# Hybrid attention block: the block search moved to block ends, transposes moved at stage entries and before the output, last rows in quarters

**Profiler page.** The page is one execution under the profiler, slowest core; times in us unless marked ns, Lnnn a source line. Parts: engine busy times, 40 slices in busy tenths (PEclk is TensorE's granted clock), DMA queues, the critical chain, the costliest instruction groups (busy, mean ns, idle before and its releaser), DMA issues.

```text
span 1333.0 us, 28931 instructions; the slowest of 8 cores (1320.3 to 1333.0 us)
## 1 busy us (share of the span) xinstructions
PE 1253.7 (94%) x8854; PEld 680.9 (51%) x8854; DVE 619.6 (46%) x1603; ACT 600.8 (45%) x1104; POOL 232.0 (17%) x562
## 2 busy tenths in 40 slices
PE   2699999889999999898999999999999999999997
PEld 1345556545556556565655544545544444444443
DVE  1525544465644435664342355766633332434333
ACT  2646521256656566676666413536622231112121
POOL 0000000133312212432120102636500010000000
PEclk9899999999999999999999999999999999999998
DMA  7938172700020003001200213003050794343422
GB/s 162 236 114 209 45 128 50 149 12 20 13 52 11 14 9 63 18 16 29 48 2 1 53 29 75 11 4 66 2 127 1 114 144 153 154 162 127 167 118 95
DMA packets 37583, 99.96 MB, mean 75 GB/s; under 512 B 12480, under 2 KB 27200, under 8 KB 27584
## 3 DMA queue, kind: packets, MB, share of 16 engines
q0 software_dynamic: 10992, 36.93, 16.4%
q1 hardware_dynamic: 26448, 61.19, 13.5%
HBM read 118.26 MB, written 16.78 MB: 101 GB/s over the span
## 4 chain that ended last, share of the span: by engine, by line
PE 87%; DVE 5%; DMA 4%; issue 2%; ACT 1%; DVEq 0%; SPq 0%; POOL 0%; ACTq 0%; POOLq 0%
PE bk L873 29%; PE pvt L1058 17%; PE sc L873 16%; PE pvt L959 7%; PE sc L933 6%; PE sc L936 3%; PE bk L883 3%; DMA KV<-x 2%; DMA R<-w_big 1%; PE pvt L1003 1%; PE pvt L898 1%; PE pvt L985 1%; DVE U L1309 1%; DVE QYA L1309 1%; PE pvt L855 1%
## 5 line engine op out<-in xcount | busy, mean ns | idle before, releaser
L873 PE MATMUL bk<-R,HT 128*128 128x512 bf16 (+1 forms) x1952 | 517.4, 368 | 8.9 <-DMA R<-w_big 6.3
L1162 ACT ACTIVATE px<-sc 128x512 bf16<-128x512 f32 (+4 forms) x576 | 284.3, 499 | 160.2 <-PE sc L936 71.4
L873 PEld LDWEIGHTS bk<-R,HT 128*128 128x128 bf16 x1952 | 180.8, 98 | 161.4 <-issue 30.0
L873 PE MATMUL sc<-R,HT 128*128 128x512 bf16 x864 | 198.3, 384 | 0.0
L959 PE MATMUL pvt<-KV,px 128*128 128x129 bf16 x1648 | 185.2, 223 | 4.4 <-DVE U L1289 2.0
L933 PE MATMUL sc<-QYA,KV 128*128 128x512 bf16 (+3 forms) x544 | 180.7, 332 | 2.1 <-ACT px L1162 1.4
L959 PEld LDWEIGHTS pvt<-KV,px 128*128 128x128 bf16 x1648 | 132.0, 99 | 94.5 <-issue 15.1
L873 PEld LDWEIGHTS sc<-R,HT 128*128 128x128 bf16 x864 | 83.4, 99 | 92.5 <-issue 4.5
L829 POOL TENSOR_SCALAR_AFFINE_SELECT px<-px 128x128 bf16<-128x128 bf16 x256 | 78.1, 308 | 238.5 <-ACT px L1162 234.7
L1214 DVE TENSOR_TENSOR ta<-bk,rt 128x512 f32<-128x512 f32 (+2 forms) x80 | 44.7, 558 | 113.8 <-PE bk L873 106.8
L1058 PE MATMUL pvt<-HT,QYA 128*128 128x512 bf16 x384 | 90.7, 379 | 0.0
(11 more groups left out here) (157 smaller groups left out, 1446.6 us busy)
## 6 DMA issues: line engine op xcount, KB each, us to landing
R<-w_big POOLq DMA_DIRECT2D x20, 1024.0 KB, 13.6
KV<-x SPq DMA_DIRECT2D x19, 1024.0 KB, 7.1
R<-x SPq DMA_DIRECT2D x8, 1024.0 KB, 4.8
out<-KV SPq DMA_DIRECT2D x8, 1024.0 KB, 3.9
out<-R SPq DMA_DIRECT2D x8, 1024.0 KB, 3.8
rt<-ropeA SPq DMA_DIRECT2D x64, 96.0 KB, 2.2
HT<-w_out POOLq DMA_DIRECT2D x6, 1024.0 KB, 12.5
QYA<-x SPq DMA_DIRECT2D x5, 1024.0 KB, 6.6
```

Source lines behind the costliest of these rows:

```text
L873: i = e.matmul(p.BK[b.bank][:, 0:b.w], lhsT=p.HT[:, kc, b.tt * 128:(b.tt + 1) * 128], rhs=w_[:, kc, :], start=(kc == 0), stop=(kc == 15))
L1162: e.activation(out=p.PX[s.f % NPX][0:rows, s.lo:s.hi], in_=p.BK[s.f % 2][0:rows, s.lo:s.hi], func=ACTF.Exp, scale=1.0 / math.sqrt(128.0)). ...
```

**Timings so far.**

| | before |
|---|---|
| median of 3 runs | 1334.36 us (1330.1 to 1334.91) |
| the profiled execution | 1334.05 us |
| its span on the slowest core, core 6 | 1333.0 us (all cores 1320.3 to 1333.0) |
| granted TensorE clock, core 6 | 0.983 |
| TensorE busy | 1253.7 us, 94% of the span |
| VectorE busy | 619.6 us, 46% |
| ScalarE busy | 600.8 us, 45% |
| GpSimd busy | 232.0 us, 17% |
| chain that ended last, share on TensorE | 87% |

**Reference program.**

```python
h = _rmsnorm(x, norm_g[l])
proj = h @ w_in[l]
...
o_cmp, p_cmp = _compressed_attention(qa, kc, vc)
sel_idx = _select_blocks(p_cmp, S)          # 16 of 32 blocks of 64 keys, per query
o_sel = _selected_attention(qa, _rope(ksa), vsa, sel_idx)
o_win = _banded_attention(qa, _rope(kwa), vwa, 512)
o_a = gates[..., 0:1] * o_cmp + gates[..., 1:2] * o_sel + gates[..., 2:3] * o_win
y_a = o_a.reshape(B, S, WIDTH_A) * jax.nn.silu(za)
o_b = _banded_attention(qb, _rope(kb), vb, 128, sink=sinks)
y_b = o_b.reshape(B, S, WIDTH_B) * jax.nn.silu(zb)
x = x + jnp.concatenate([y_a, y_b], axis=-1) @ w_out[l]
...
return _rmsnorm(x, final_g)
```

**Modification.** A search that is due is put behind the end of the next dense block, or after 8 steps where none ends by then (4 before). At the entry of each attention stage the two transposes left over are no longer both put behind the first block: one stands in its middle. In the first two steps of the second attention stage, six more dense matmuls each are issued ahead of the values. The last two transposes stand behind the first and the second output block, not before them. For the last row tile the sum of squares, the scaling and the store are each cut into four pieces of 512 columns; the four sums of squares are added by one more VectorE instruction.

```diff
--- before.py
+++ after.py
@@ -160,7 +160,7 @@
         b.bid, b.tt, b.bank, b.w, b.own = bid, tt, bank, WIDTH[bid], own
 
         b.prev = self.bank_of.get(bank)
-        b.kt0 = b.prev.j + 1 if b.prev is not None and b.prev.own else self.turned_in.get(bank, 0)
+        b.kt0 = max(b.prev.j + 1 if b.prev is not None and b.prev.own else 0, self.turned_in.get(bank, 0))
         b.nbt0 = self.nbt_in.get(bank, 0)
         self.bank_of[bank] = b
         b.n, b.j, b.r, b.kd0, b.rd0 = c["n"], c["j"], c["r"], c["kd"], c["rd"]
@@ -381,13 +381,16 @@
             seg = dict(last=last, todo=list(blocks), before=before, done=0, credit=0.0,
                        rate=16.0 * (len(blocks) - (i == 0)) / (last - first + 1))
             if i == 0:
-                piece(16)
+
+                piece(8)
+                o.add("kt", o.held.pop(0))
+                piece(8)
                 o.turn()
                 o.add(head, [o.bank_of[0], o.bank_of[1]])
                 seg["credit"] = 0.0
         if f0 + i in TOPK_AT:
             search = TOPK_AT[f0 + i]
-            found = i + 4
+            found = i + 8
         if search is not None and i == found:
             o.add("topk", search)
             search = None
@@ -399,6 +402,8 @@
             o.add("s", steps[i])
         if seg is not None:
             seg["credit"] += seg["rate"]
+        if i < la and head == "attn_b":
+            piece(6)
         if i >= la:
             s = steps[i - la]
             if seg is not None and seg["credit"] >= 1:
@@ -484,13 +489,18 @@
         o.dense(ZB1, t)
         if t in (4, 8, 12):
             o.add("load", "wo%d" % (t // 4 - 1))
-    o.turn()
+
+    for m, b in enumerate(o.held):
+        o.add("out", m)
+        o.add("kt", b)
     return o
 
 
 ORDER = plan_order()
 BLOCKS = ORDER.blocks
 NB = len(BLOCKS)
+
+NKT = sum(1 for _it in ORDER.items if _it[0] == "kt")
 
 
 def blk_of(bid, tt):
@@ -595,6 +605,7 @@
     p.RSTD = sb("rstd", [128, NT], F32)
     p.SS = sb("ss", [128, NT], F32)
     p.SS2 = sb("ss2", [128, NT], F32)
+    p.SSQ = sb("ssq", [128, 4], F32)
     p.RS2 = sb("rs2", [128, NT], F32)
     p.EPS_T = sb("eps_t", [128, 1], F32)
     p.ESINK = sb("esink", [128, 16], F32)
@@ -648,6 +659,7 @@
     p.dve_pm, p.dve_kr, p.dve_gate = sem("dve_pm"), sem("dve_kr"), sem("dve_gate")
     p.dve_fin, p.dve_pvfree, p.dve_selc, p.dve_nb = sem("dve_fin"), sem("dve_pvfree"), sem("dve_selc"), sem("dve_nb")
     p.dve_add, p.dve_y, p.dve_rs2 = sem("dve_add"), sem("dve_y"), sem("dve_rs2")
+    p.act_sq4, p.dve_s4 = sem("act_sq4"), sem("dve_s4")
 
     p.pool_m, p.pool_pos, p.pool_one, p.pool_selb = sem("pool_m"), sem("pool_pos"), sem("pool_one"), sem("pool_selb")
     return p
@@ -723,11 +735,15 @@
         if tt >= 3:
             e.wait_ge(p.dve_y, tt - 2)
             e.dma_start(out=ov[tt - 3], in_=p.XO[(tt - 3) % 4]).then_inc(p.d_out[(tt - 3) % 4], 16)
-    for tt in range(NT - 3, NT):
+    for tt in range(NT - 3, NT - 1):
         e.wait_ge(p.dve_y, tt + 1)
         e.dma_start(out=ov[tt], in_=p.XO[tt % 4]).then_inc(p.d_out[tt % 4], 16)
     for i in range(4):
-        e.wait_ge(p.d_out[i], 16 * (NT // 4))
+        c = slice(512 * i, 512 * i + 512)
+        e.wait_ge(p.dve_y, NT + i)
+        e.dma_start(out=ov[NT - 1][:, c], in_=p.XO[(NT - 1) % 4][:, c]).then_inc(p.d_out[(NT - 1) % 4], 16)
+    for i in range(4):
+        e.wait_ge(p.d_out[i], 16 * (NT // 4 + (3 if i == (NT - 1) % 4 else 0)))
 
 
 def pool_program(p):
@@ -844,7 +860,6 @@
 def pe_program(p):
     e = p.nc.tensor
     e.wait_ge(p.d_c1, 32)
-    n_kt = 0
 
     def prep(t):
         e.wait_ge(p.act_hb, t + 1)
@@ -1005,15 +1020,37 @@
                     clear = False
         i.then_inc(p.pe_pv, 1)
 
+    def output(m):
+
+        tt, blk = m // 4, (3, 0, 1, 2)[m % 4]
+        if m == 0:
+            e.wait_ge(p.dve_pvfree, NU)
+            e.wait_ge(p.act_kt, NKT - 2)
+        if tt == NT - 2 and blk == 3:
+            e.wait_ge(p.act_kt, NKT)
+        if tt == 0:
+            if blk == 3:
+                e.wait_ge(p.d_w[R1], 32 * 7)
+            else:
+                e.wait_ge(p.d_wo[blk], 32)
+        if m >= 4:
+            e.wait_ge(p.dve_add, m - 3)
+        for c in range(16):
+            y = p.QYA[:, c, :] if c < 8 else p.QB[c // 4 - 2][:, c % 4, :]
+            i = e.matmul(p.BK[3 + m % 4][:, 0:512], lhsT=y[:, tt * 128:(tt + 1) * 128],
+                         rhs=p.WO[blk][:, c, :], start=(c == 0), stop=(c == 15))
+        i.then_inc(p.pe_o, 1)
+
     for it in ORDER.items:
         kind = it[0]
         if kind == "prep":
             prep(it[1])
+        elif kind == "out":
+            output(it[1])
         elif kind == "mm":
             matmuls(it[1], it[2], it[3])
         elif kind == "kt":
             turn(it[1])
-            n_kt += 1
         elif kind == "hid":
             hidden(it[1])
         elif kind == "cout":
@@ -1040,25 +1077,8 @@
                 values_b(it[1])
         elif kind == "nbt":
             left_out(it[1], it[2], it[3])
-
-    e.wait_ge(p.dve_pvfree, NU)
-    m = 0
-    for tt in range(NT):
-        e.wait_ge(p.act_kt, n_kt if tt == NT - 1 else n_kt - 1)
-        for blk in (3, 0, 1, 2):
-            if tt == 0:
-                if blk == 3:
-                    e.wait_ge(p.d_w[R1], 32 * 7)
-                else:
-                    e.wait_ge(p.d_wo[blk], 32)
-            if m >= 4:
-                e.wait_ge(p.dve_add, m - 3)
-            for c in range(16):
-                y = p.QYA[:, c, :] if c < 8 else p.QB[c // 4 - 2][:, c % 4, :]
-                i = e.matmul(p.BK[3 + m % 4][:, 0:512], lhsT=y[:, tt * 128:(tt + 1) * 128],
-                             rhs=p.WO[blk][:, c, :], start=(c == 0), stop=(c == 15))
-            i.then_inc(p.pe_o, 1)
-            m += 1
+    for m in range(2, 4 * NT):
+        output(m)
 
 
 def act_program(p):
@@ -1172,14 +1192,26 @@
             e.wait_ge(p.pool_selb, 1)
             e.copy(out=p.SELB[0:32, Q_SEL[u.Q], :], in_=p.BKb[it[2]][0:32, 0:512]).then_inc(p.act_selb, 1)
     for tt in range(NT):
-        e.wait_ge(p.dve_add, 4 * tt + 4)
-        if tt >= 1:
-            e.wait_ge(p.act_s2, 2 * tt)
-        e.activation(out=p.JUNK, in_=p.XO[tt % 4], func=ACTF.Square, accum_out=p.SS2[:, tt:tt + 1]
-                     ).then_inc(p.act_s2, 1)
-        e.wait_ge(p.act_s2, 2 * tt + 1)
-        e.activation(out=p.SS2[:, tt:tt + 1], in_=p.SS2[:, tt:tt + 1], func=ACTF.Sqrt, scale=1.0 / D,
-                     bias=p.EPS_T[:, 0:1]).then_inc(p.act_s2, 1)
+        if tt == NT - 1:
+
+            for i, blk in enumerate((3, 0, 1, 2)):
+                c = slice(blk * 512, (blk + 1) * 512)
+                e.wait_ge(p.dve_add, 4 * tt + i + 1)
+                if i == 0:
+                    e.wait_ge(p.act_s2, 2 * tt)
+                e.activation(out=p.JUNK[:, c], in_=p.XO[tt % 4][:, c], func=ACTF.Square, accum_out=p.SSQ[:, i:i + 1]
+                             ).then_inc(p.act_sq4, 1)
+            e.wait_ge(p.dve_s4, 1)
+        else:
+            e.wait_ge(p.dve_add, 4 * tt + 4)
+            if tt >= 1:
+                e.wait_ge(p.act_s2, 2 * tt)
+            e.activation(out=p.JUNK, in_=p.XO[tt % 4], func=ACTF.Square, accum_out=p.SS2[:, tt:tt + 1]
+                         ).then_inc(p.act_s2, 1)
+            e.wait_ge(p.act_s2, 2 * tt + 1)
+        i = e.activation(out=p.SS2[:, tt:tt + 1], in_=p.SS2[:, tt:tt + 1], func=ACTF.Sqrt, scale=1.0 / D,
+                         bias=p.EPS_T[:, 0:1])
+        i.then_inc(p.act_s2, 1)
 
 
 def dve_program(p):
@@ -1410,12 +1442,22 @@
             e.tensor_tensor(out=xs[:, blk * 512:(blk + 1) * 512], in0=p.BK[3 + m % 4][:, 0:512],
                             in1=xs[:, blk * 512:(blk + 1) * 512], op=ALU.add).then_inc(p.dve_add, 1)
             m += 1
-        e.wait_ge(p.act_s2, 2 * tt + 2)
+        if tt == NT - 1:
+            e.wait_ge(p.act_sq4, 4)
+            e.tensor_reduce(out=p.SS2[:, tt:tt + 1], in_=p.SSQ[:], op=ALU.add, axis=mybir.AxisListType.X
+                            ).then_inc(p.dve_s4, 1)
+        e.wait_ge(p.act_s2, 2 * tt + (1 if tt == NT - 1 else 2))
         e.reciprocal(out=p.RS2[:, tt:tt + 1], in_=p.SS2[:, tt:tt + 1]).then_inc(p.dve_rs2, 1)
         e.wait_ge(p.dve_rs2, tt + 1)
         if tt == 0:
             e.wait_ge(p.d_fg, 16)
         xs3 = xs.rearrange("p (k c) -> p k c", k=16)
+        if tt == NT - 1:
+            for i in range(4):
+                c = slice(4 * i, 4 * i + 4)
+                e.scalar_tensor_tensor(out=xs3[:, c, :], in0=xs3[:, c, :], scalar=p.RS2[:, tt:tt + 1], in1=p.FG[:, c, :],
+                                       op0=ALU.mult, op1=ALU.mult).then_inc(p.dve_y, 1)
+            break
         e.scalar_tensor_tensor(out=xs3, in0=xs3, scalar=p.RS2[:, tt:tt + 1], in1=p.FG, op0=ALU.mult, op1=ALU.mult
                                ).then_inc(p.dve_y, 1)
```

**Estimate beforehand.** TensorE, busy 94% of the span and working in order, was taken to bound the kernel; 6 + 2.5 + 1.5 + 2 = 12 us, less about 1 us coming back, gave 1323.5 us, range 1317 to 1330 us.

**Effect.** New time over old: 0.9908, so faster.

The changed kernel took 1320.26 us (median of 4, 1319.24 to 1321.26) beside 1334.63 us before; the ratio is 0.9908 with a 95% interval of 0.9891 to 0.9925, so 1.1 to 0.75% off, 12.3 us by the ratio; the two medians are 14.4 us apart. (Of 4 to 14 executions of a kernel a few took 1383 to 1547 us with a whole die slowed; the ratios leave them out.)

The account below looks back on a forecast made before the run.

Parts of the forecast that it names:

- The search: Behind a block's end, the search frees transposes of 7.4 us waits; 1.5 us returns at value matmuls; net 6 us.
- The entries of the two attention stages: At both attention stage entries, spread transposes and extra matmuls cover waits of 0.82 and 0.92 us: 2.5 us gained.
- Before the output: The last transpose's 1.15 us wait for the gate vanishes, the similar one before stays; with issue time, 1.5 us gained.
- The tail: Behind the last addition, one quarter of the 1.91 us square remains and the first store starts earlier: net 2 us.
- the strongest way to slower: Fuller TensorE granted less clock: a 0.012 fall costs 19 us, ending about 1342 us; slower by over 0.5%: chance 0.03.

**Why the prediction was right, and where its terms were off.**

The forecast was 1323.5 us with 1317 to 1330, against 1320.26 us measured: the direction and the range held, and the forecast gain of 11 us stands against 12.3 us by the ratio. The main cause of the outcome is what was forecast: waits of TensorE, which bounds the kernel (busy 94% of the span), were taken away by reordering. Of the 11.2 us by which the mean of the eight cores fell, from the first attention scores to the end, about 7.4 us are waits and tail work taken away, and about 3.5 us are stretches of half TensorE clock that were gone, most of them (22 of 26) behind those waits; both are estimates from the rows below. Moving the search of key blocks alone behind block ends made the kernel 7.6 us faster (ratio 0.9943, 0.9925 to 0.9961), and putting it back into the changed kernel cost about 4.0 us by the ratios, 5.5 us by that mean. The forecast missed one whole term, though, and three of its terms were too large:

- The search, no longer ahead of a block's rotary turn on VectorE: forecast 7.4 us of waits of TensorE's transposes removed, 1.5 us given back, net 6. The three waits of 3.47, 2.04 and 1.92 us did go, but 3.2 us came back, not 1.5: 1.15 us of the same transposes at the third place, 0.43, 0.58 and 0.71 us of the transposes that need the search's own result, and 0.37 us for the copy after them. They came back at the consumer of the search, not at VectorE's finish (the scaling of the values) of the next attention unit, which the forecast had named. Waits alone are worth 4.2 us there.
- The entries of the two attention stages, with one transpose moved into a block and more dense matmuls issued early: forecast 2.5 us. The second entry gave 1.1 us of waiting (0.82 and 0.92 us became 0.66). The first lost about 1 us: its transposes no longer waited 0.82 us, but TensorE ran into a wait of 1.79 us for VectorE, whose chain of rotary turn, gate preparation (a reciprocal of 2.55 us) and first finish sets the pace there. With the transposes and matmuls moved alone, the first attention stage took about 553.2 us and not 552.1 on cores with equal clock. The forecast looked at the last wait before the scores and not at the next one behind it.
- Before the output, with the last two transposes behind output blocks: forecast 1.5 us by one wait of 1.15 us less, the other staying, and some issue time. Two waits of 1.15 us became one of 1.25 us: about 1.1 us.
- The tail, with the last row tile in quarters: forecast 2 us. With the quarters alone, the tail took 8.3 to 9.2 us and not 10.3 to 10.4, and the kernel 1331.94 us and not 1333.08. Right, and for the reasons given.
- What the forecast left out: the clock. It named as the strongest way to slower that a fuller TensorE is granted less clock. The opposite was measured: the granted clock of a core rose from 0.983 to 0.991 up to 0.992 to 0.995. Its price was too high as well: it took the whole 12.7 us between two cores as the cost of 0.008 of clock, but one of them reached its first scores 8.3 us later (262.8 and 254.5 us), and only 4.4 us lie behind them. On the slowest core before, seven stretches at half clock (1.2 GHz), 3.4 us each, followed waits behind the first scores; on the slowest core after there was one. Of the six that went, five followed waits that the change had taken away or shortened, and one a wait of 2.02 us that it had left alone. Cores of the kernel before with seven such stretches took 1070.1 to 1070.2 us from the first scores to the end, and those with three 1065.6 to 1065.9 us, so 1.1 us for each. Six of them are about 6.5 us (an estimate, 6 times 1.1) of the 13.9 us between the slowest cores; over the mean of eight cores, 4.5 stretches became 1.25, which is about 3.5 of 11.2 us. In a kernel with the quarters alone, where no wait had changed, the mean was 3.25 and not 4.5, so the share is no closer than by some 1.4 us. That idleness brings them was shown by filling the three search waits with matmuls on zeros: no transpose came earlier, the stretch behind the third search went from 8 of 8 cores to 0 of 8, and the kernel took 1330.47 us and not 1332.25 (ratio 0.9986, 0.9976 to 0.9996).

The Trainium skill states this rule in "TensorE: Matmul & The Clock Gate", section "What's actually happening": "the default state is throttled, and activity releases the throttle". This case's traces agree: full clock through windows of 12 to 15 us at each of the places on the slowest core after, half clock (0.57 to 0.60 over 4 us) behind the waits before.

So the sum came out near by errors that offset each other, which is luck: the waits and the tail gave 4.2 + 1.1 - 1.0 + 1.1 + 2.0 = 7.4 us where the forecast had 11 us in all, and the clock, which it had only as a danger, gave about as much back (some 3.5 us in the mean of the cores).

What stays open: what each part is worth in the total. By the ratios the moved transposes and matmuls alone (7.5 us), the search alone (7.6 us) and the tail (1.9 us) add up to 17 us, more than the 12.3 us of the whole; each has a width of 1.7 to 2.6 us to each side. By the medians they are 6.5, 6.1 and 1.1 us, 13.7 together, beside 14.4 for the whole. By the mean sums of the profiled executions they are 3.6, 5.1 and 3.2 us, 11.9 together, beside 11.2. So it is not shown that the parts overlap. The total times do not tell which of search and entries is worth more; the stages say the search. Whether the first entry would gain with VectorE's reciprocal moved ahead was not tried.

**What to carry to other kernels.**

On an engine that is busy 94% of the span, a wait costs itself. On TensorE it can bring a stretch at half clock as well, here 1.1 to 1.7 us more each time, always behind the wait of 3.47 us and on some cores behind those of 2 us. So price a removed wait by the wait plus what the windows behind it show, on all cores. When work on a helper engine is moved behind something, look for the next consumer of that work and of what it now delays, as 3.2 of 7.4 us came back there. Compare kernels of many cores stage by stage from a common mark, as start-up alone spread the cores by 9 us here.

**What the runs showed of the hardware.**

Where it was left as before, the third search wait (3.47 us) was followed by half clock on 32 of 32 cores, the waits of 1.92 and 2.04 us on 6 and 7 of 32, the two waits of 1.15 us before the output, 0.4 us of work apart, on 21 of 32, and the group of short waits at the third search after the change (1.15, 0.71 and 0.37 us within 4.3 us) on 6 of 16. The same wait in the same program thus brings the stretch on some cores and not on others. Cores of one execution with seven stretches and with three differ by 4.3 us from the first scores on (1070.1 and 1065.8 us). A stretch of 3.4 us costs 1.7 us where TensorE is full behind it: in the kernel before, the output projection took 222.5 us on the core whose stretch fell wholly into it, 221.7 to 222.3 us on the six whose stretch began 0.4 to 1.2 us ahead of it, and 220.8 us on the one that had none there. Matmuls on an all-zero stationary tile keep the full clock as well: with 24 of them in the third search wait the stretch stood on 0 of 8 cores.
